# The last local pair of a hybrid encoder kernel: where the last weight strips are split, when V is turned, and in which order the output projection gets Y

## The chip, the cores and the metric

The kernel runs on one core of a Trainium2 chip. The metric is the device time of one execution in microseconds (us), the median of several runs. Engines: TensorE (PE, with its weight loads shown apart as PEld), VectorE (DVE), ScalarE (ACT), GpSimd (POOL), and SyncE (SP), which here only issues DMAs. ACT issues some DMAs too.

## The reference

A trunk of two layers on x of 1 x 1024 x 1024 float32. The part that matters here is the mixer of layer 0: 16 heads, 8 of dilated window attention (A) and 8 of two-dimensional neighbourhood attention (B), whose outputs are joined and projected.

```python
def even_mixer(h, w_in, w_out, rpb):
    proj = (h @ w_in).astype(jnp.float32)
    qa, ka, va, qb, kb, vb = jnp.split(proj, cuts, axis=-1)
    ya = dilated_mixture_attention(heads(qa), heads(ka), heads(va))
    yb = neighborhood_attention(heads(qb), heads(kb), heads(vb), rpb)
    y = jnp.concatenate([ya, yb], axis=1).transpose(0, 2, 1, 3).reshape(B, T, W_A + W_B)
    return y.astype(h.dtype) @ w_out
...
x = x + even_mixer(rmsnorm(x, a0_norm), a0_w_in, a0_w_out, a0_rpb)
x = x + swiglu(rmsnorm(x, g), wg, wu, wd)
```

After it come a SwiGLU block, a layer with differential attention, another SwiGLU block and a last RMSNorm.

## The kernel before, in words

Everything is kept transposed: 8 chunks of 128 features by 1024 tokens. Each float32 operand of a product is split into a high part in fp32r and a low part (what is left), and a product is three matmuls: high by high, high by low, low by high. The high part is a copy on ACT, the low part a subtraction on DVE (POOL for keys and queries).

Layer 0's mixer runs head pair by head pair, P = 0 to 7; pairs 0 to 3 are of kind A and are called near and far below, pairs 4 to 7 are local (kind B). P = 7 is the last local pair. A pair is 8 tiles of 128 queries, n = 0 to 7. In a tile PE computes the scores of the next tile (`qk`, L2462), DVE adds the bias and takes the minimum (`ttr`, L1760), ACT takes the exponential of each of the pair's two heads (`exp`, L1141), PE turns the exponentials (`turn`, L2501), ACT and DVE write the two parts of what was turned (`hi` L1182, `lo` L1835), and PE multiplies them by V (`pv`, L2545) in every second tile. ACT and DVE bring that product to Y (`y_copy` L1231, `y_add` L1844). In the gaps of these steps PE computes the projections of the pair ahead (`fill`, L2381). For P = 7 there is nothing ahead, and the only fill is its own V (second half, in tile 0). `evac` (L1715) scales it into FS, `tv` (L2395) turns V in two batches, and `vhi` (L1175) and `vlo` (L1738) write its parts.

The weights come in strips of 128 columns, in two halves x = 0 and 1, by a DMA from `wstrips` into WR. `w_split` makes the high part on ACT (L1036) and the low part on DVE (L1601) into a slot of WS. WR has one buffer for each half, so SP loads half x of strip w only when the semaphore `w_lo` says that the low part of half x of strip w - 1 is written:

```python
e.wait_ge(S["w_lo"], 2 * w + x - 1)
e.dma_start(WR[:, x, :], wstrips[w - (W_ATTN[1] - STRIPS) * layer, x]).then_inc(S[f"raw_full{x}"], 16)
```

Strips 24 and 25 hold the first two column blocks of the output projection. During P = 7 both are split: `w + 3` is strip 24 and `w + 4` is strip 25 (w is 21).

The order of work is written out by hand on each engine: the tables `splits(P)`, `turned_v`, `Y_AT`, `Y_LOW_AT` and `Y_ORDER` tell in which tile a step stands, and each engine takes its instructions in that order. `Y_ORDER[0]` is the order in which the output projection takes the 8 chunks of Y; the chunk in place i is item i. `y_high` (L1287, ACT) and `y_low` (L1982, DVE) make the parts of an item; `op_item(0, i)` (L2296 to L2298, PE) is 12 matmuls on it, for two column blocks. PE takes the items in this order: turn (7, 7, head 0), item 0, turn (7, 7, head 1), item 1, pv, item 2, pv, item 3, 16 small matmuls (L2657), items 4 to 7.

The chunks come from different places. Chunks 0 to 3 (pairs of kind A) are merged on POOL from two branches: `merge_start` (L931) multiplies MY by the weights MA, `merge_rest` multiplies MZ by a second MA (L940) and adds it to MY (L944). The merge of chunk 3 happens during P = 7. Chunks 4, 5 and 6 are loaded and then scaled on POOL by `y_scale` (L973), after the merge in POOL's order; `ymul_done` counts them. SP's queue from the end of the attention on is, in order: both halves of strip 25 (L570), the second MA (`merge_second(3)`, L607), chunk 2 (L629), chunks 4 and 5 (L682), the scales of chunks 4 and 5 (YQ, L588), chunk 6 (L688), the scales of chunk 6 (L588), the store of merged chunk 3 (L633), its load (L629), then x (L574).

Of the kernel before, what the change touches and what calls it, by code (L numbers as in the profile page):

```python
# [20 lines left out]
KC = D // 128  # L21
# [4 lines left out]
NQ = T // 128  # L26
# [61 lines left out]
def build(nc, x_in, wstrips, wdown, gains, subln, lams, ali_a, ali_c, tab_b, out):  # L88
# [197 lines left out]
    def late(P):  # L286

        return P >= 4
# [200 lines left out]
    def splits(P):  # L489

        if P < 3:
            return {1: (4, P % 2, 6), 3: (5, 1 - P % 2, 8), 5: (6, P % 2, 10)}
        if kind_of(P) == "B":
            slot = strip_of(P, 0) % 2
            return {0: (3, 0, 4)} if P == 7 else {0: (3, 1 - slot, 4), 1: (4, slot, 6), 4: (5, 1 - slot, 8)}
        if P == 15:
            return {1: (3, 0, 5), 3: (4, 1, 6)}
        if P == 3:
            return {0: (4, 1, 6), 3: (5, 0, 8)}
        return {1: (3, 0, 5), 2: (4, 1, 6), 5: (5, 0, 8)}  # L500

    def turned_v(P, n):

        if P == 0 and n < 2:
            return ([(0, 0), (0, 1)], [(0, 2), (0, 3)]) if n == 0 else ([(0, 4), (1, 0)], [(1, 1)])
        if 3 <= P < 8:
            return ([(P, 0)], [(P, 1)]) if late(P) and n == 1 else ([], [])
        if late(P):
            first, second = {0: ([], [0]), 1: ([1], [])}.get(n, ([], []))
            return [(P, b) for b in first], [(P, b) for b in second]  # L510
        first, second = {1: ([0], [1]), 3: ([2], [3]), 5: ([4], [])}.get(n, ([], []))
        return [(P + 1, b) for b in first], [(P + 1, b) for b in second]

    Y_AT = {2: 0, 3: 1, 4: 2, 5: 3, 6: 4, 7: 5}
    Y_LOW_AT = {3: [0], 5: [1], 7: [2, 3]}
    SQUARED_AT = {2: [0, 1], 3: [2], 4: [3, 4], 5: [5, 6]}
    Y_ORDER = [[0, 1, 2, 4, 3, 5, 6, 7], list(range(KC))]

    def at_slots(P, n, m, kind, half):

# [508 lines left out]
    def act_program(e):  # L1029
# [276 lines left out]
        def attention_mixed():  # L1306
            begin(0)
            for P, n, after, last, more in order(0):
# [3 lines left out]
                    kq_high(*v)  # L1312
                if n == 7 and 1 <= P <= 4:
                    weights_exp(P - 1)
                if P == 7 and n == 6:
                    w_split(w + 4, 1, 0, ("fill_done", 6 * P + 6))
                if last:
                    y_copy(*last, 0, kind_of(last[0]))
                hi(P, n, 0, kind)
# [5 lines left out]
                for v in middle(P, n):  # L1325
                    if v[1] >= 2 and late_scores:
                        kq_high(*v)
                if after:
                    exp(*after, 0, kind_of(after[0]))
                for v in middle(P, n):  # L1330
                    if v[1] >= 2 and not late_scores:
                        kq_high(*v)
                for v in first:
                    vhi(*v)
                if after and (kind == "A" or P == 7):
                    exp(*after, 1, kind_of(after[0]))
                if last:
# [258 lines left out]
    def dve_program(e):  # L1596
# [291 lines left out]
        def attention_mixed():  # L1888
            begin(0)
            for P, n, after, last, more in order(0):  # L1890
                kind, w = kind_of(P), strip_of(P, 0)
                first, second = turned_v(P, n)
                late_scores = kind == "A" and n == NQ - 1
                for v in evacuated(P, n):
                    if n != 1 or P not in (1, 2):
                        evac(*v)
                if n and lower_later(P, n - 1):
                    lo(P, n - 1, 1, kind)
                if late_scores:
                    lo(P, n, 0, kind)  # L1900
                    for v in middle(P, n):
                        evac(*v)
                for m in range(2):
                    if after:
                        ttr(*after, m)
                if P == 7 and n == 6:
                    w_split(w + 4, 1)
                if last:
                    y_add(*last, 0)
                if n < NQ - 1:  # L1910
                    lo(P, n, 0, kind)
                if not late_scores:
                    for v in middle(P, n):
                        evac(*v)
                if kind == "B" and n == NQ - 1:
                    lo(P, n, 0, kind)
                if P == 7:
                    for i in Y_LOW_AT.get(n, []):
                        y_low(0, Y_ORDER[0][i], i)
                for v in first:  # L1920
                    vlo(*v)
                if last:
                    y_add(*last, 1)
                if n == 0 and 2 <= P <= 5:
                    weights_last(P - 2)
                if P in (1, 2) and n == 0:
                    evac(P + 1, 0)
                if not lower_later(P, n):
                    lo(P, n, 1, kind)
                for v in second:  # L1930
                    vlo(*v)
                if n in splits(P):
                    w_split(w + splits(P)[n][0], splits(P)[n][1])
                if n == 6 and 1 <= P <= 4:
                    weights_first(P - 1)
                if n == NQ - 1 and P >= 4:
                    recip(P)
            y_low(0, Y_ORDER[0][4], 4)
            y_add(7, NQ - 1, 0)
            y_low(0, Y_ORDER[0][5], 5)  # L1940
            y_add(7, NQ - 1, 1)
            y_low(0, Y_ORDER[0][6], 6)

        def attention_diff():
            begin(1)
# [1029 lines left out]
```

## Time and profile before

| | us |
|---|---|
| median of 3 runs | 2536.93 (2536.89 to 2537.68) |
| the profiled execution's own time | 2532.99 |
| its span | 2531.0 |
| PE busy | 2502.5 (99%) |
| DVE busy | 1758.6 (69%) |
| ACT busy | 1155.8 (46%) |
| POOL busy | 413.7 (16%) |
| mean granted TensorE clock | 0.997 of full speed |

The profiled execution is 3.9 us under the median of the runs, so a change is worked out against the profiled execution, and its difference is put on the median. A view called the timeline lists instructions by start, merged where the same one repeats; "idle before <-releaser" is how long the engine had waited and for what. The last local pair runs from about 464.6 to 500.8 us of the span.

### The profile page before, as it was taken

Reading aid. Unit: us, or ns where it says so; the run is one execution under the profiler, and the core shown is the slowest. Engines: PE = TensorE matmul, PEld = TensorE weight load, DVE = VectorE, ACT = ScalarE, POOL = GpSimd, SP = SyncE. Lnnn points to the kernel's source line nnn. Section 1 sums busy time; section 2 is a strip of 40 time slices with the busy share of each in tenths; the row PEclk is TensorE's granted clock in tenths of the full one; section 3 lists DMA queues with packets and bytes.
Section 4 is the critical chain, followed back from the end, with each engine's and each line's share of the span. In section 5 each row is a group of like instructions: output and inputs, shape, how many; then the busy total and the mean of one; then the engine's idle time right before and its main releaser. Section 6 shows DMA issues by size and latency. Waiting matters only on the chain.

```text
span 2531.0 us, 34993 instructions
## 1 busy us (share of the span) xinstructions
PE 2502.5 (99%) x12931; PEld 2065.0 (82%) x12931; DVE 1758.6 (69%) x2647; ACT 1155.8 (46%) x2016; POOL 413.7 (16%) x320
## 2 busy tenths in 40 slices
PE   9999999899999999999999999999999999999998
PEld 7888777688888888888888888888888888888887
DVE  6556565656878878666577777777657878887654
ACT  6555554625333333444455455556343333334434
POOL 1001022400332333100000000000002333232001
PEclk9999999999999999999999999999999999999999
DMA  3222253633444444866211111111334444447764
GB/s 130 61 60 74 53 134 94 186 127 117 147 178 162 146 171 166 316 216 210 80 48 50 50 50 50 48 49 71 117 108 143 168 155 164 156 154 268 237 194 145
DMA packets 189171, 332.38 MB, mean 131 GB/s; under 512 B 59728, under 2 KB 67792, under 8 KB 180816
## 3 DMA queue, kind: packets, MB, share of 16 engines
q1 hardware_dynamic: 154208, 320.62, 37.5%
q10 hardware_dynamic: 34800, 9.60, 1.8%
q8 instruction: 101, 1.65, 0.3%
q14 instruction: 62, 0.51, 0.1%
HBM read 238.24 MB, written 91.91 MB: 130 GB/s over the span
## 4 chain that ended last, share of the span: by engine, by line
PE 93%; issue 2%; DVE 2%; ACT 1%; DMA 1%; SPq 1%; POOL 0%; ACTq 0%; POOLq 0%; DVEq 0%
PE PS L2381 20%; PE PS L2296 18%; PE PS L2297 18%; PE PS L2298 18%; PE PS L2545 4%; PE PS L2477 4%; PE PS L2501 3%; PE PS L2493 1%; PE PS L2448 1%; PE PS L2522 1%; PE PS L2395 1%; PE PS L2462 1%; PE PS L2304 1%; PE PS L2526 1%; PE PS L2438 0%
## 5 line engine op out<-in xcount | busy, mean ns | idle before, releaser
L2381 PE MATMUL PS<-HH,WS 128*128 128x512 f32 x1536 | 515.9, 402 | 3.5 <-DVE HL L1623 1.1
L2381 PEld LDWEIGHTS PS<-HH,WS 128*128 128x128 f32 x1536 | 285.5, 188 | 59.9 <-issue 1.6
L2381 PE MATMUL PS<-HL,WS 128*128 128x512 f32 x768 | 301.4, 393 | 0.0
L2097 DVE TENSOR_TENSOR SPLIT<-RAWI,SPLIT 128x1024 fp32r<-128x1024 f32 x154 | 194.2, 1265 | 149.9 <-ACT SPLIT L1450 149.9
L1450 ACT ACTIVATE SPLIT<-RAWI 128x1024 fp32r<-128x1024 f32 x154 | 162.9, 1060 | 205.7 <-PE PS L2298 152.2
L2296 PE MATMUL PS<-TH,WS 128*128 128x512 f32 x640 | 249.2, 389 | 2.3 <-ACT SIL L1442 2.3
L2298 PE MATMUL PS<-TH,WS 128*128 128x512 f32 x640 | 249.0, 389 | 0.0
L2297 PE MATMUL PS<-TL,WS 128*128 128x512 f32 x640 | 249.0, 389 | 0.0
L2296 PE MATMUL PS<-SPLIT 128*128 128x512 f32 x616 | 240.2, 390 | 0.0
L2298 PE MATMUL PS<-SPLIT 128*128 128x512 f32 x616 | 239.7, 389 | 0.0
L2297 PE MATMUL PS<-SPLIT 128*128 128x512 f32 x616 | 239.7, 389 | 0.0
L2296 PE MATMUL PS<-FH,WS 128*128 128x512 f32 x608 | 236.9, 390 | 0.0
L2298 PE MATMUL PS<-FH,WS 128*128 128x512 f32 x608 | 236.6, 389 | 0.0
L2297 PE MATMUL PS<-FL,WS 128*128 128x512 f32 x608 | 236.5, 389 | 0.0
L1424 ACT ACTIVATE WS<-WR 128x512 fp32r<-128x512 f32 x136 | 85.1, 629 | 242.0 <-PE PS L2298 116.6
L1760 DVE CUSTOM_DVE_ANT_0 PS<-PS,BIASC 128x1024 f32<-128x1024 f32 x128 | 154.2, 1246 | 24.4 <-PE PS L2477 23.3
L2381 PEld LDWEIGHTS PS<-HL,WS 128*128 128x128 f32 x768 | 145.0, 189 | 25.2
L2041 DVE TENSOR_TENSOR WS<-WR,WS 128x512 fp32r<-128x512 f32 x136 | 118.3, 871 | 61.1 <-ACT WS L1424 61.1
L2041 DVE TENSOR_TENSOR WS<-UR,WS 128x512 fp32r<-128x512 f32 x120 | 106.0, 884 | 71.5 <-ACT WS L1424 71.3
L1424 ACT ACTIVATE WS<-UR 128x512 fp32r<-128x512 f32 x120 | 75.8, 632 | 153.5 <-PE PS L2298 113.7
L2296 PEld LDWEIGHTS PS<-TH,WS 128*128 128x128 f32 x640 | 120.1, 188 | 28.1 <-ACT SIL L1442 3.2
L1145 ACT ACTIVATE EC<-PS,ST 128x1024 f32<-128x1024 f32 x128 | 141.2, 1114 | 3.8 <-DVE ST L1760 3.8
(274 smaller groups left out, 4969.8 us busy)
## 6 DMA issues: line engine op xcount, KB each, us to landing
WR<-wstrips SPq DMA_DIRECT2D x224, 256.0 KB, 2.7
RAWI<-ab_scratch SPq DMA_DIRECT2D x154, 256.0 KB, 4.2
ab_scratch<-SIL SPq DMA_DIRECT2D x132, 256.0 KB, 2.0
WD<-wdown SPq DMA_DIRECT2D x22, 1024.0 KB, 7.5
wd_scratch<-WD SPq DMA_DIRECT2D x22, 1024.0 KB, 3.9
RAWI<-wd_scratch SPq DMA_DIRECT2D x88, 256.0 KB, 3.3
UR<-wstrips SPq DMA_DIRECT2D x80, 256.0 KB, 3.3
RAWI<-wdown SPq DMA_DIRECT2D x66, 256.0 KB, 3.8
```

What stands on the lines that cost most here:

```text
L1145: e.activation(e_tile(kind, m, n)[:, 0:128 * nk], banks(S_BANK[m], 2)[:, 0:128 * nk], ACT.Exp, scale=-1.0, bias=ST[:, n % 2, m:m + 1], acc ...
L1424: e.activation(WS[:, slot, 0, :], src, ACT.Copy).then_inc(S["w_hi"], 1)
L1450: e.activation(SPLIT[m % 6][:, 0], RAWI[:, m % 4], ACT.Copy).then_inc(S["ihi"], 1)
L1760: e.tensor_tensor_reduce(out=s, in0=s, in1=(table if kind == "C" else table[:, m, :])[:, c:c + 128 * nk], scale=-1.0 if kind == "B" else 1 ...
L2041: e.tensor_tensor(WS[:, slot, 1, :], src, f(WS[:, slot, 0, :]), ALU.subtract).then_inc(S["w_lo"], 1)
L2097: e.tensor_tensor(SPLIT[m % 6][:, 1], RAWI[:, m % 4], f(SPLIT[m % 6][:, 0]), ALU.subtract).then_inc(S["ilo"], 1)
L2296: e.matmul(ps, wh, xh, start=start, stop=False, skip_group_check=on)
L2297: e.matmul(ps, wh, xl, start=False, stop=False, skip_group_check=on)
L2298: return e.matmul(ps, wl, xh, start=False, stop=stop, skip_group_check=on)
L2381: last = e.matmul(ps, wt, xt, start=g == 0, stop=g == 23)
L2477: last = e.matmul(PS[:, S_BANK[m] + c // 4, 0:wd], QS[r, a, q], KS[r, P % 2, b, k], start=i == 0, stop=i == 2)
L2545: last = e.matmul(PS[:, bank, lo_:hi_], v, p, start=i == 0, stop=i == len(todo) - 1)
```

## The change

It touches only P = 7 and what follows it. The split of strip 24 moves from the end of tile 0 to the end of tile 2, and that of strip 25 from the head of tile 6 to the end of tile 4. Both batches of V are turned in one go before the second head's turn of tile 1, and their high parts are made ahead of the exponentials. The low parts of items 0 and 1 move from tiles 3 and 5 to the ends of tiles 5 and 7; those of items 2 and 3 move from tile 7 to behind the pair. In `Y_ORDER` chunk 5 changes places with chunk 3: items 4 and 5 are now chunks 5 and 3.

```diff
@@ splits
-            return {0: (3, 0, 4)} if P == 7 else {0: (3, 1 - slot, 4), 1: (4, slot, 6), 4: (5, 1 - slot, 8)}
+            return {2: (3, 0, 4), 4: (4, 1, 6)} if P == 7 else {0: (3, 1 - slot, 4), 1: (4, slot, 6), 4: (5, 1 - slot, 8)}
@@ turned_v
         if 3 <= P < 8:
+            if P == 7:
+                return ([(P, 0), (P, 1)], []) if n == 1 else ([], [])
@@ tables
-    Y_LOW_AT = {3: [0], 5: [1], 7: [2, 3]}
+    Y_LOW_AT = {5: [0], 7: [1]}
-    Y_ORDER = [[0, 1, 2, 4, 3, 5, 6, 7], list(range(KC))]
+    Y_ORDER = [[0, 1, 2, 4, 5, 3, 6, 7], list(range(KC))]
@@ ACT, attention_mixed
-                if P == 7 and n == 6:
-                    w_split(w + 4, 1, 0, ("fill_done", 6 * P + 6))
...
+                if P == 7:
+                    for v in first:
+                        vhi(*v)
                 if after:
                     exp(*after, 0, kind_of(after[0]))
...
-                for v in first:
-                    vhi(*v)
+                if P < 7:
+                    for v in first:
+                        vhi(*v)
@@ DVE, attention_mixed
-                if P == 7 and n == 6:
-                    w_split(w + 4, 1)
...
-                if P == 7:
-                    for i in Y_LOW_AT.get(n, []):
-                        y_low(0, Y_ORDER[0][i], i)
...
                 if not lower_later(P, n):
                     lo(P, n, 1, kind)
+                if P == 7:
+                    for i in Y_LOW_AT.get(n, []):
+                        y_low(0, Y_ORDER[0][i], i)
...
+            y_low(0, Y_ORDER[0][2], 2)
+            y_low(0, Y_ORDER[0][3], 3)
+            y_add(7, NQ - 1, 0)
             y_low(0, Y_ORDER[0][4], 4)
-            y_add(7, NQ - 1, 0)
-            y_low(0, Y_ORDER[0][5], 5)
             y_add(7, NQ - 1, 1)
-            y_low(0, Y_ORDER[0][6], 6)
+            for i in (5, 6):
+                y_low(0, Y_ORDER[0][i], i)
```

SP's own order does not change. This is its queue behind the loads of strip 25, which wait for `w_lo`, that is for the split of strip 24 (before; the changed kernel has the same rows):

```order
L570 DMA WR<-wstrips 128x512 [waits w_lo] x2
L607 DMA MA<-a_scratch 64x1024 [waits mg_done]
L607 DMA MA<-a_scratch 64x1024
L629 DMA Y<-y_scratch 128x1024 [waits ym_out,fill_done]
L682 DMA Y<-y_scratch 128x1024 [waits y_out1,y_out0] x2
L588 DMA YQ<-l_scratch 64x1024 [waits rows_out]
```

What moved is the event that opens this queue: the DVE half of strip 24's split. ACT in tile 0 and the start of tile 1, before:

```order
L1182 ACTIVATE ATB<-PS 128x2x128 [waits pv_done,t_done]
L1256 DMA y_scratch<-YS 1024x1x16 [waits y_done] x2
L1036 ACTIVATE WS<-WR 128x512 [waits raw_full0,fill_done]
L1036 ACTIVATE WS<-WR 128x512 [waits raw_full1]
L1182 ACTIVATE ATB<-PS 128x3x128 [waits pv_done,t_done]
```

And ACT at the end of tile 2 in the changed kernel, where the split now stands behind item 0's high part:

```order
L1143 ACTIVATE E<-PS,ST 128x384 [waits t_done,ttr_done] x2
L1233 ACTIVATE YS<-PS 64x2x16x8 [waits y_out1,pv_done]
L1184 ACTIVATE ATB<-PS 128x3x128 [waits pv_done,t_done]
L1289 ACTIVATE HH<-YE 128x1024 [waits yl_full0,fill_done]
L1038 ACTIVATE WS<-WR 128x512 [waits raw_full0,fill_done]
L1038 ACTIVATE WS<-WR 128x512 [waits raw_full1]
```

The third place is DVE in tile 7 of the changed kernel. ATB rows are `lo`, HL rows are `y_low`; the first HL row is item 1:

```order
L1839 TENSOR_TENSOR ATB<-PS,ATB 128x2x128 [waits hi_done] x2
L1986 TENSOR_TENSOR HL<-YE,HH 128x1024 [waits yhi_done]
L1792 RECIPROCAL LR<-LS 128x16 [waits exp_done]
L1796 COPY BIAS<-LR 128x1024 [waits rec_done]
L1986 TENSOR_TENSOR HL<-Y,HH 128x1024 [waits yhi_done] x2
```

Before, item 1's low part stood in tile 5; now it stands behind `lo` of tile 7's second head.

## Rows read from the trace of the kernel before

**Rows 1.** The page: the chain of work that ended last, by engine.
```profile
PE 93%; issue 2%; DVE 2%; ACT 1%; DMA 1%; SPq 1%; POOL 0%; ACTq 0%; POOLq 0%; DVEq 0%
```
**Rows 2.** PE's waits, 512 to 900 us: waiter, releaser, total, times, longest.
```profile
PE PS L2296 <- ACT SIL L1442: 0.7, 1, 0.7
```
**Rows 3.** Windows: us, busy PE, PEld, DVE, ACT, POOL, PEclk, DMA share, GB/s.
```profile
470.00:476.00 6.00, 3.53 (x27) 2.44 (x26) 4.66 (x9) 3.69 (x10) 3.37 (x4) 1.00 1.07 324
476.00:482.00 6.00, 4.68 (x27) 3.91 (x28) 4.36 (x11) 4.19 (x11) 2.16 (x3) 0.73 1.01 319
...
494.00:500.00 6.00, 5.82 (x22) 4.73 (x22) 3.31 (x9) 3.52 (x10) 2.90 (x2) 0.57 0.45 160
```
**Rows 4.** Timeline, tiles 0 to 2: start, us, engine, line, operation.
```profile
470.20 1.15 ACT L1036 ACTIVATE WS<-WR 128x512 fp32r<-128x512 f32 x2 [0.81 <-PE PS L2381]
470.87 1.91 DVE L1601 TENSOR_TENSOR WS<-WR,WS 128x512 fp32r<-128x512 f32 x2 [1.02 <-ACT WS L1036]
472.71 0.68 DVE L1715 TENSOR_TENSOR FS<-PS,RSTD 128x512 f32<-128x512 f32 x1
473.44 0.65 PE L2395 MATMUL PS<-IDENT,FS 128*128 128x128 f32 x4 [2.05 <-DVE FS L1715]
477.32 0.92 PE L2545 MATMUL PS<-ATB,VS 128*128 128x256 f32 x6 [1.74 <-DVE VS L1738]
```
**Rows 5.** Timeline of SP, the queue behind strip 24.
```profile
471.68 1.46 SPq L570 DMA_DIRECT2D WR<-wstrips  x2
473.40 1.09 SPq L607 DMA_DIRECT2D MA<-a_scratch  x2
...
477.13 2.37 SPq L588 DMA_DIRECT2D YQ<-l_scratch  x4
```
**Rows 6.** Tile MA, its two issues at 473.4 us: time to landing.
```profile
DMA to landing us min/median/max: 4.3/5.1/5.8
```
**Rows 7.** Timeline of POOL: merges of two pairs and the first scaling.
```profile
457.48 3.32 POOL L944 TENSOR_TENSOR MY<-MY,MZ 128x256 f32<-128x256 f32 x4
...
479.84 3.33 POOL L940 TENSOR_TENSOR MZ<-MZ,MA 128x256 f32<-128x256 f32 x4 [6.47 <-DMA MA<-a_scratch]
483.12 4.30 POOL L944 TENSOR_TENSOR MY<-MY,MZ 128x256 f32<-128x256 f32 x4
487.37 4.70 POOL L973 TENSOR_TENSOR Y<-Y,YQ 128x1024 f32<-128x1024 f32 x2
```
**Rows 8.** Timeline of ACT and DVE: items 0 and 3, strip 25's split, tile 6.
```profile
481.12 1.05 ACT L1287 ACTIVATE HH<-YE 128x1024 fp32r<-128x1024 f32 x1
491.98 1.08 ACT L1287 ACTIVATE HH<-Y 128x1024 fp32r<-128x1024 f32 x1
492.92 1.17 ACT L1036 ACTIVATE WS<-WR 128x512 fp32r<-128x512 f32 x2
494.26 1.28 DVE L1601 TENSOR_TENSOR WS<-WR,WS 128x512 fp32r<-128x512 f32 x2
494.52 0.49 ACT L1182 ACTIVATE ATB<-PS 128x384 fp32r<-128x384 f32 x1
```
**Rows 9.** Timeline, tile 7 and the first items.
```profile
496.49 0.66 PE L2501 MATMUL PS<-IDENT,E 128*128 128x128 f32 x2 [0.18 <-DVE ATB L1835]
496.87 0.77 PE L2296 MATMUL PS<-HH,WS 128*128 128x512 f32 x1
...
500.79 0.38 PE L2501 MATMUL PS<-IDENT,E 128*128 128x128 f32 x2
500.93 0.48 PE L2296 MATMUL PS<-HH,WS 128*128 128x512 f32 x1
501.21 0.39 ACT L1182 ACTIVATE ATB<-PS 128x256 fp32r<-128x256 f32 x1 [0.65 <-PE PS L2501]
...
503.77 0.81 PE L2545 MATMUL PS<-ATB,VS 128*128 128x256 f32 x6
504.43 1.22 DVE L1982 TENSOR_TENSOR HL<-Y,HH 128x1024 fp32r<-128x1024 f32 x1
```

## The prediction

> **What bounds the kernel now.** I read the page first, then PE's waits behind the changed stretch, then that stretch in windows, and last its timeline engine by engine. The chain of work that ended last is 93% PE [rows 1], and from 512 to 900 us PE waits only once, 0.7 us [rows 2]. So PE is full from the output projection on, and what the change does to the moment when PE gets through the first items goes to the end one for one. Before that, PE is not full: from 470 to 476 it is busy 3.53 of 6 us and from 476 to 482 4.68, and the granted clock falls to 0.73 of full speed in the window at 476 and to 0.57 in that at 494 [rows 3]. Here the pair is bound by a ring of short steps on DVE, ACT and PE. A step on DVE or ACT that is moved into this ring costs its own length unless its engine is idle there, and one that is moved out gives it back.
>
> **V, the term that gains.** The split of strip 24 holds DVE from 470.87 to 472.78, and the evacuation of V starts only at 472.71, though ACT's wait shows that the last matmul of its fill ended at 470.20. PE waits 2.05 us for it, and 1.74 us more before the first product with V at 477.32 [rows 4]. Without the split the evacuation starts at 470.20. That alone is 472.71 - 470.20 = 2.5 us. Besides, ACT no longer puts an exponential and a high part of the turned scores (0.49 for such a one [rows 8], and I take the same for the exponential) between the two batches of V; of these 1.0 I take 0.8, since PE is at its own turn until about 471.2. The product with V comes at 474.0: **-3.3 us** at tile 2. The bounds are 2.5 and, if both waits of PE vanish, 3.8.
>
> **The two splits at the ends of tiles.** In tile 2 the split stands behind item 0's high part on ACT. Item 0 began at 481.12 [rows 8] and now begins at 481.12 - 3.3 = 477.8; it takes 1.05, the ACT half 1.15 [rows 4], the last DVE half ends some 0.7 to 1.0 later (0.67 from ACT's first start to DVE's, 1.28 for both at 494.26 [rows 4, 8]). So strip 24 is split at about 481.0 instead of 472.8. DVE first waits for ACT and then holds the next tile's minimum, so the ring also loses about 2.5 us here and as much in tile 4. Against it, strip 25's split leaves tile 6, where it cost 1.17 on ACT and 1.28 on DVE, about 2 us between item 3 and the turn of tile 7, and item 1's low part leaves tile 5. Up to item 3 on ACT the ring alone then arrives between 493 and 494, against 491.98 before [rows 8].
>
> **SP's queue, the term that decides.** The load of strip 25 waits for strip 24's low part, and behind it in SP's queue stand the second MA, chunks 2, 4, 5 and 6, their scales and the store of chunk 3. Before, strip 25 went out at 471.68 and MA at 473.40, right behind [rows 5]. Now strip 25 waits until about 480.4 and 481.0, and MA goes out at 481.0 + 0.6 = 481.6. It landed 6.44 us after its issue before (POOL starts at 479.84 [rows 5, 7]; the two halves took 4.3 to 5.8 each, with 0.5 between the issues [rows 6]). The DMA engines were full then (share 1.07 [rows 3]) and are emptier now; I take 6.0: 487.6. POOL then multiplies (3.33), adds (3.32 or 4.30, I take 3.8, since one of two such passes ran at each) and scales chunk 4 (half of 4.70) [rows 7]: 487.6 + 3.3 + 3.8 + 2.4 = **497.1**, where it was 487.37 + 2.35 = 489.7. The scales were issued 3.7 behind MA and had landed when POOL wanted them, 487.37 - 477.13 = 10.2 later [rows 5, 7]; now issued at 485.3, they land by 495.5, at the very worst 0.8 later than POOL wants them.
>
> Item 3 is chunk 4 in both kernels, and its high part stands on ACT at the end of tile 5, ahead of everything of tile 6. It had no wait at 491.98; now ACT stands until 497.1, **+5.1 us**. From item 3 to the turn of tile 7 it took 496.49 - 491.98 = 4.5 us [rows 8, 9]; with the split out, I count 0.95 + 0.4 + 1.1 = 2.5 (item 3's high part 491.98 to 492.92; a copy of Y; a high part of 0.49, its low part and the hand-over to PE). So the turn starts at 499.6 instead of 496.49, **+3.1 us**. The same blocked queue delays chunk 3, but by its order the chunk is now item 5, over 10 us later: nothing. The bounds of this term: MA landing 4.8 to 6.4 after its issue, the split 1 us earlier or 1 us later, the addition at 3.32 or 4.30. Chunk 4 then comes between 494.4 and 499.0, and the term is +0.4 to +5.0.
>
> Here stands the skill's rule on shared ports. The split took 1.91 us on DVE at 470.87 and 1.28 at 494.26 [rows 4, 8]; POOL was at work beside the first and mostly idle beside the second. The Trainium skill (SBUF — State Buffer, "SBUF: two separate sides") says that DVE and GpSimd share a port pair for instructions with two SBUF inputs, that it is an exclusive lock, and that the other engine blocks meanwhile; the trace agrees in sign. By that rule POOL's merge, which now lies beside a whole split and a low part of Y on DVE, would take up to 2.5 us more than 3.32, and the sum would be some 2 us higher.
>
> **Item 0.** It took 500.79 - 496.87 = 3.92 us, where item 1 took 503.77 - 500.93 = 2.84 [rows 9]: the granted clock was at its lower level, 1.2 GHz, for the first part of it, and at 2.4 GHz for the rest (0.57 on average from 494 to 500 [rows 3]). Now PE is idle for some 4 us ahead of item 0, from the last turn of tile 6 on, so it starts at the lower level as well. At that level throughout it would take twice 2.84 at the most, 5.7. I take 4.4 between 3.9 and 5.7, nearer to the row at hand: **+0.5 us**.
>
> **The low part of item 1.** The old kernel went from the turn at 500.79 to item 1 at 500.93 [rows 9]. Now item 1's low part is behind `lo` of the same turn: turn to high part 0.42, 0.39 for it, about 0.45 for the low part and the hand-over, 1.22 for item 1's low part (and 0.06 to PE) [rows 9]: 2.54 instead of 0.14, **+2.4 us**. Nothing covers it: PE's next instruction is item 1. The low parts of items 2 and 3 then have item 1's 2.84 us and a product as cover against a reciprocal of 16 columns, one copy and 1.22 for the first of them, and cost nothing; if that cover were gone, item 2 would wait 1.22 more. Order of Y: 0.
>
> **Sum.** 3.1 + 0.5 + 2.4 = +6.0 us. On the profiled execution 2532.99 that is 2539.0; its own time is 3.9 under the median, so for the median 2536.93 + 6.0 = **2542.9**. With the bounds: 0.4 + 0 + 2.4 = +2.8 to 5.0 + 1.8 + 2.4 = +9.2.
>
> **The rivals.**
> *The queue's delay is hidden.* If MA lands early and the ring arrives at item 3 no earlier than chunk 4, tile 7 starts where it did (gains and losses in the ring about cancel) and only item 1's stall is left: +2.4, 2539.3. For it: the ring reaches item 3 at 493 to 494 by itself. Against: even the low bound of chunk 4 is 494.4. Chance 0.16.
> *The clock stays low.* PE idles some 4 us ahead of item 0 and 2.4 us again ahead of item 1. If the clock is still at 1.2 GHz through both, item 0 costs up to 5.7 (+1.8) and item 1 5.7 - 2.84 = 2.8 more: 3.1 + 1.8 + 2.4 + 2.8 = +10.1, 2547.0. For it: in the window at 494 it was low most of the time though PE was busy 5.82 of 6 us [rows 3]; against: it had risen again before item 0 was through. The Trainium skill (TensorE: Matmul & The Clock Gate, Part 1) has it that the clock is halved unless activity holds it up, and the fall at 476, behind the window in which PE was busy for 3.53 of 6 us [rows 3], agrees. Chance 0.14.
> *Faster: the ring keeps what V gives.* If the splits at the ends of tiles fall into idle time of ACT and DVE, and POOL's chain fits in before ACT wants chunk 4, then 3.3 for V, 1.2 for the split out of tile 6 and 1.9 for item 1's low part out of tile 5 stand against 2.4: -4.0, 2532.9. It decides if chunk 4 is scaled by about 489, which needs MA issued before 474. For it: DVE and ACT are busy only 4.4 and 4.2 of 6 us at 476 [rows 3]. Against: `w_lo` opens SP's queue, and it comes in tile 2. Chance 0.15.
> That the change would not do what it says is excluded: the order of all engines shows it.
>
> **How the numbers follow.** The forecast has 0.55, the rivals 0.16, 0.14 and 0.15. The range takes in the forecast, the hidden queue (down to 2537) and the low clock (2547.0, and half a us for its bounds), and leaves the gain out. 0.2% is 5.1 us, about what a measurement of this kernel can tell from no change. Of the forecast's 0.55 some 0.39 lies above +5.1, and all of the low clock's 0.14: slower 0.53. The hidden queue's 0.16, the rest of the forecast and most of the gain lie within: 0.42. Faster 0.05.
>
> **What would show it.** In the changed profile: PE's wait ahead of V's transposes gone and the first product near 474; L572 of SP near 480.5 and MA near 481.6; POOL's second multiplication starting near 487.6; ACT idle 3 us or more before item 3's copy (L1289) with POOL as releaser; turn of tile 7 near 499.6; PE idle 2.4 us ahead of item 1, released by DVE's L1986. I am wrong if ACT finds chunk 4 ready, or if the turn of tile 7 starts before 496.

## The result, and the profile after

| | before | after |
|---|---|---|
| median, runs side by side | 2535.25 us (20 runs, 2530.84 to 2538.29) | 2540.14 us (20 runs, 2535.16 to 2544.87) |
| ratio, 95% interval | 1 | 1.0021 [1.0014, 1.0028] |
| the profiled execution's own time | 2532.99 us | 2541.42 us |
| its span | 2531.0 us | 2539.4 us |

The change costs 0.0021 x 2535 = 5.3 us (3.5 to 7.1). The forecast was +6.0 and 2542.9. The two profiled executions differ by 8.4 us, more than the medians: that of before lies 2.3 under its median, that of after 1.3 over its own. So the size of the loss is taken from the ratio, and the profile tells where it arises. Line numbers from the diff on are 2 to 4 higher in the changed kernel (L2296 is L2300, L2501 L2505, L2545 L2549, L1287 L1289, L1601 L1605, L1982 L1986).

The page of the changed kernel, the chain by engine, is close to that of [rows 1]:

```profile
PE 94%; issue 2%; DVE 1%; DMA 1%; ACT 1%; SPq 1%; POOL 0%; ACTq 0%; POOLq 0%; DVEq 0%
```

PE's waits from 464 to 900 us, changed kernel (waiter, releaser, total, times, longest):

```profile
PE PS L2549 <- issue: 5.2, 1, 5.2
PE PS L2505 <- DVE ATB L1839: 2.7, 3, 1.8
PE PS L2549 <- DVE ATB L1839: 2.5, 1, 2.5
PE PS L2300 <- DVE HL L1986: 2.1, 1, 2.1
...
PE PS L2549 <- DVE VS L1742: 0.5, 1, 0.5
```

Before, the same view had 2.0 us for FS, 1.7 for VS and waits of at most 1.3 for ATB. The waits for V are down from 3.8 to 0.5 us, and in their place stand 5.2, 2.5, 1.8 and 2.1. The same stretch in windows (columns as in [rows 3]):

```profile
470.00:476.00 6.00, 5.47 (x42) 4.15 (x41) 4.89 (x13) 3.02 (x8) 2.80 (x4) 1.00 0.86 231
476.00:482.00 6.00, 3.54 (x27) 2.19 (x25) 3.73 (x9) 5.37 (x13) 0.00 (x0) 1.00 0.00 0
```

PE is ahead in the first window, 5.47 us busy instead of 3.53 [rows 3]; then it falls back. POOL is idle and no byte moves from 476 to 482, while SP stands at its wait. SP and POOL in the changed kernel show it (timeline):

```profile
481.44 0.93 SPq L572 DMA_DIRECT2D WR<-wstrips  x2
482.42 1.09 SPq L609 DMA_DIRECT2D MA<-a_scratch  x2
483.61 0.53 SPq L631 DMA_DIRECT2D Y<-y_scratch  x1
...
489.46 3.31 POOL L942 TENSOR_TENSOR MZ<-MZ,MA 128x256 f32<-128x256 f32 x4 [16.23 <-DMA MA<-a_scratch]
492.71 4.19 POOL L946 TENSOR_TENSOR MY<-MY,MZ 128x256 f32<-128x256 f32 x4
496.97 8.12 POOL L975 TENSOR_TENSOR Y<-Y,YQ 128x1024 f32<-128x1024 f32 x3
```

The answering rows of ACT and DVE (timeline), changed kernel:

```profile
476.28 0.38 ACT L1233 ACTIVATE YS<-PS 64x256 f32<-64x256 f32 x1 [1.42 <-DMA y_scratch<-YS]
...
479.12 1.05 ACT L1289 ACTIVATE HH<-YE 128x1024 fp32r<-128x1024 f32 x1
...
480.72 1.29 DVE L1605 TENSOR_TENSOR WS<-WR,WS 128x512 fp32r<-128x512 f32 x2 [0.91 <-ACT WS L1038]
490.31 1.06 ACT L1289 ACTIVATE HH<-Y 128x1024 fp32r<-128x1024 f32 x1 [1.20 <-DMA Y<-y_scratch]
491.92 2.64 DVE L1605 TENSOR_TENSOR WS<-WR,WS 128x512 fp32r<-128x512 f32 x2 [2.22 <-ACT WS L1038]
497.25 3.17 DVE L1986 TENSOR_TENSOR HL<-YE,HH 128x1024 fp32r<-128x1024 f32 x1
499.38 1.06 ACT L1289 ACTIVATE HH<-Y 128x1024 fp32r<-128x1024 f32 x1 [2.63 <-POOL Y L975]
507.91 1.22 DVE L1986 TENSOR_TENSOR HL<-YE,HH 128x1024 fp32r<-128x1024 f32 x1
```

ACT's first copy of a product waited 1.42 us for the store of YS that was still under way; before, the product with V came 3 us later and found the store done. Strip 25's split took 2.64 us and item 0's low part 3.17, both beside POOL; the same low part of item 1 took 1.22 with POOL idle. ACT waited 2.63 us for chunk 4. PE in the same kernel:

```profile
474.25 0.92 PE L2549 MATMUL PS<-ATB,VS 128*128 128x256 f32 x6 [0.53 <-DVE VS L1742]
496.13 1.94 PE L2549 MATMUL PS<-ATB,VS 128*128 128x256 f32 x8 [5.21 <-issue]
502.09 0.41 PE L2505 MATMUL PS<-IDENT,E 128*128 128x128 f32 x2 [1.82 <-DVE ATB L1839]
502.32 0.47 PE L2300 MATMUL PS<-HH,WS 128*128 128x512 f32 x1
506.74 0.38 PE L2505 MATMUL PS<-IDENT,E 128*128 128x128 f32 x2
509.18 0.50 PE L2300 MATMUL PS<-HH,WS 128*128 128x512 f32 x1 [2.06 <-DVE HL L1986]
```

The row at 496.13 says "issue". It can only start once the low part of the turned scores is written, which DVE does from 495.48 to 496.03, behind the split at 491.92 and the two minima: it is DVE's wait.

Measured from SP's issue of YE (468.60 before, 469.01 after) up to PE's 16 small matmuls (510.68 and 520.52), the stretch grew from 42.1 to 51.5 us: +9.4. Of these, 5.2 arise up to the turn of tile 7 (33.1 after the issue instead of 27.9), 0.5 in item 0, 2.3 ahead of item 1 (2.44 instead of 0.14) and 1.6 in item 1, which took 513.62 - 509.18 = 4.44 us instead of 2.84 (item 0 starts 0.15 sooner behind its turn, which gives the 9.4). From the 16 small matmuls to the end it is 2018.9 us where it was 2020.3: PE waited 1.6 us for ACT (L1442) once in the kernel before, between 1900 and 2000 us, and did not in the changed one. With the 0.4 by which YE is late already, 0.4 + 9.4 - 1.4 = 8.4 us is the difference of the two spans. That end took 2018.9 to 2021.6 in the thirteen traces, so a pair of traces can differ by up to 2.7 us there alone.

What led to the turn of tile 7 is told by the chain of waits, here in order of time (start, us, what), behind item 0's high part at 479.12:

```profile
480.72 1.30 DVE WS L1605 x2
...
483.61 6.68 DMA Y<-y_scratch
...
491.92 2.64 DVE WS L1605 x2
...
497.34 3.09 DVE HL L1986
```

The split of strip 24, then SP's queue (chunk 2 goes out right behind MA, lands 6.7 us later, and is item 2 on ACT), then the split of strip 25, then item 0's low part. ACT's wait for chunk 4 (POOL's L975) is not in this chain, but it ties with it: item 3 at 499.38 leads to a high part that ends at 501.35, and DVE comes to the matching low part at 501.41.

### The profile page after: what moved, and what is told of

Its sections match the earlier page's. It is cut to its first block, busy times and chain, and to the rows that moved or that the text cites. A ratio compares the mean times of both kernels' runs of the same rounds, so it can differ in the third digit from the quotient of the medians.

```text
span 2539.4 us, 34993 instructions
## 1 busy us (share of the span) xinstructions
PE 2505.5 (99%) x12931; PEld 2067.8 (81%) x12931; DVE 1762.2 (69%) x2647; ACT 1155.0 (45%) x2016; POOL 414.9 (16%) x320
## 4 chain that ended last, share of the span: by engine, by line
PE 94%; issue 2%; DVE 1%; DMA 1%; ACT 1%; SPq 1%; POOL 0%; ACTq 0%; POOLq 0%; DVEq 0%
PE PS L2385 20%; PE PS L2300 18%; PE PS L2302 18%; PE PS L2301 18%; PE PS L2549 4%; PE PS L2481 4%; PE PS L2505 3%; PE PS L2497 1%; PE PS L2452 1%; PE PS L2526 1%; PE PS L2399 1%; PE PS L2308 1%; PE PS L2466 1%; PE PS L2530 1%; PE PS L2442 0%
## 5 line engine op out<-in xcount | busy, mean ns | idle before, releaser
L2300 PE MATMUL PS<-TH,WS 128*128 128x512 f32 x640 | 249.1, 389 | 0.9 <-ACT SIL L1446 0.9
L2300 PE MATMUL PS<-SPLIT 128*128 128x512 f32 x616 | 240.2, 390 | 0.0
L2300 PE MATMUL PS<-FH,WS 128*128 128x512 f32 x608 | 236.9, 390 | 0.0
L1764 DVE CUSTOM_DVE_ANT_0 PS<-PS,BIASC 128x1024 f32<-128x1024 f32 x128 | 154.3, 1246 | 24.4 <-PE PS L2481 23.4
L2300 PEld LDWEIGHTS PS<-TH,WS 128*128 128x128 f32 x640 | 120.1, 188 | 26.3 <-ACT SIL L1446 1.3
```

Source lines behind the costliest of these rows:

```text
L1764: e.tensor_tensor_reduce(out=s, in0=s, in1=(table if kind == "C" else table[:, m, :])[:, c:c + 128 * nk], scale=-1.0 if kind == "B" else 1 ...
L2300: e.matmul(ps, wh, xh, start=start, stop=False, skip_group_check=on)
```

## The experiments

Two theories. **Queue and place** (mine): the loss comes from SP's queue, opened late by strip 24's split, from the two splits in the ring, and from item 1's low part. **Rivals**: only item 1's stall and the clock matter, the queue being hidden; or V's gain never was there. Eleven kernels ran. Each ratio is to runs of the kernel before, made beside it on the same chip. The changed kernel itself was not run again in these batches (e1 to e4 on one chip, e5 to e11 on another), so a comparison with it goes by two ratios, each with its interval. The last column is the profiled execution's own time.

| kernel | median / before | ratio, 95% | profiled |
|---|---|---|---|
| SP's loads freed (e1) | 2539.43 / 2536.80 | 1.0015 [1.0006, 1.0024] | 2537.86 |
| item 1's low part early (e2) | 2538.16 / 2536.80 | 1.0010 [1.0001, 1.0019] | 2537.40 |
| both (e3) | 2535.01 / 2536.80 | 0.9999 [0.9990, 1.0008] | 2536.33 |
| strip 24's split back in tile 0 (e4) | 2539.00 / 2536.80 | 1.0016 [1.0007, 1.0025] | 2540.00 |
| e3, and strip 25's split back in tile 6 (e5) | 2535.14 / 2535.16 | 1.0000 [0.9991, 1.0009] | 2535.72 |
| before, with the changed order of Y (e6) | 2535.26 / 2535.16 | 0.9999 [0.9990, 1.0008] | 2537.22 |
| before, with V first (e7) | 2531.80 / 2535.16 | 0.9988 [0.9979, 0.9997] | 2531.52 |
| every step placed anew (e8) | 2531.56 / 2535.16 | 0.9988 [0.9979, 0.9997] | 2530.09 |
| e4, POOL's scaling in pieces (e9) | 2537.57 / 2536.06 | 1.0008 [0.9999, 1.0017] | 2537.57 |
| e8, POOL's scaling in pieces (e10) | 2530.82 / 2536.06 | 0.9985 [0.9976, 0.9994] | 2531.57 |
| before, with SP's queue opened late (e11) | 2543.98 / 2536.06 | 1.0031 [1.0019, 1.0043] | 2547.31 |

### Taking the terms away: e1, e2, e3

e1 is the changed kernel with one edit on SP: the loads of strip 25, which hold the queue, go out behind the scales of chunks 4 and 5.

```diff
-            raw(W_OUT[layer] + 1, layer)
+            if layer:
+                raw(W_OUT[layer] + 1, layer)
...
                 spread_sums(5)
+                raw(W_OUT[0] + 1, 0)
                 for m in range(2):
```

> The changed kernel with one thing different: SP issues both halves of strip 25 behind the scales of chunks 4 and 5, not ahead of the second MA. All splits stay where the change put them. Queue theory (SP's queue, opened late by strip 24's split, is what costs most): MA goes out near 474 again, POOL's second multiplication starts near 480, ACT has no wait ahead of items 2 and 3, the turn of tile 7 starts about 3 to 5 us earlier than in the changed kernel; about 1 to 3 us over the kernel before, near 2537.5. Rival, the ring theory (the splits at the ends of tiles cost by themselves, the queue is hidden behind them): turn of tile 7 within 1 us of the changed kernel, time 4 to 6 us over the kernel before.

Timeline of POOL and SP in e1:

```profile
473.88 1.09 SPq L609 DMA_DIRECT2D MA<-a_scratch  x2
478.70 4.29 POOL L944 TENSOR_TENSOR MZ<-MZ,MA 128x256 f32<-128x256 f32 x4 [4.85 <-DMA MA<-a_scratch]
486.27 4.71 POOL L977 TENSOR_TENSOR Y<-Y,YQ 128x1024 f32<-128x1024 f32 x2
```

MA goes out 8.5 us earlier, chunk 4 is scaled by 488.6 instead of 499.3, and ACT's waits ahead of items 2 and 3 are gone. The turn ahead of item 0 is at 497.6 in its profile: 28.6 us behind the issue of YE where it was 33.1. But the ratio fell only from 1.0021 to 1.0015, 1.5 us, within the intervals. Taken alone, this edit does not show its price in the median; the comparison of e3 with e2 below does.

e2 is the changed kernel with item 1's low part ahead of the last `lo`, and item 0's ahead of that of tile 5:

```diff
+                if P == 7 and n == 7:
+                    y_low(0, Y_ORDER[0][1], 1)
                 if not lower_later(P, n):
                     lo(P, n, 1, kind)
-                if P == 7:
-                    for i in Y_LOW_AT.get(n, []):
-                        y_low(0, Y_ORDER[0][i], i)
+                if P == 7 and n == 5:
+                    y_low(0, Y_ORDER[0][0], 0)
```

> The changed kernel with only the low part of item 1 moved ahead of the low part of tile 7's second head on DVE. Theory: PE no longer waits 2.1 us ahead of item 1, and the item runs at the full clock: 2.3 us less than the changed kernel, up to 4 with the clock; 1 to 3 us over the kernel before. If instead PE would have waited there for something else anyway (or the clock does not depend on it), less than 1 us is gained.

PE in e2: turn (7, 7, head 1), item 1, and pv behind it:

```profile
504.79 0.38 PE L2506 MATMUL PS<-IDENT,E 128*128 128x128 f32 x2
504.93 0.47 PE L2301 MATMUL PS<-HH,WS 128*128 128x512 f32 x1
...
507.78 0.81 PE L2550 MATMUL PS<-ATB,VS 128*128 128x256 f32 x6
```

The wait is gone, 0.14 us as before the change, and item 1 takes 2.85 again: the slow matmuls of item 1 came with PE's idle time ahead of it. All thirteen traces agree: in the four kernels that keep the wait of 2.06 us (the changed one, e1, e4, e9) item 1 took 4.30 to 4.45 us, in the other nine 2.83 to 2.87. The ratio fell by 0.0011, 2.8 us, against the 2.4 I had counted for the stall; the intervals touch.

e3 makes both edits.

> Both of these edits together: SP free and item 1's low part early. If the two terms are the whole loss: within 1.5 us of the kernel before, on either side. If the splits at the ends of tiles cost more than V gives, it stays 2 us or more over it.

It is back at the time of the kernel before: -0.0022, 5.6 us, all of the loss. Singly the edits gave 1.5 and 2.8. The sum of singles is within the intervals of the joint effect, so whether they help each other is not told by these runs. The prices of the two terms are best read inside this batch, eleven runs each: e3's median is 3.1 us under e2's (0.6 to 5.4, resampling the runs), which is SP's queue with item 1 mended, and 4.4 under e1's (2.0 to 6.1), which is item 1's low part with the queue mended. The second is more than the 2.4 counted, and fits the wait of 2.3 and the 1.5 to 1.6 of slow matmuls behind it. It also says that the splits at the ends of tiles, which e3 keeps, cost about what V gives, give or take 2.5 us; in e3's trace the turn of tile 7 is 30.3 us behind the issue of YE, 2.4 later than before, and item 0 took 2.85 us instead of 3.92.

### Where the splits stand: e4, e5, e9

e4 is the changed kernel with strip 24's split back where it was. SP's queue then opens early by itself.

```diff
-            return {2: (3, 0, 4), 4: (4, 1, 6)} if P == 7
+            return {0: (3, 0, 4), 4: (4, 1, 6)} if P == 7
```

> The changed kernel with only the split of strip 24 back at the end of tile 0, all else as changed. Queue theory: SP's queue opens at 472 as before, chunk 4 is in time, PE waits 2 us for V's evacuation again, item 1's stall stays: about 2 us over the kernel before. Ring theory says the same split costs 2.5 in tile 2 and 3.3 in tile 0, so that the time would be 0 to 1 us over the changed kernel's if the queue did not matter.

The queue is early (MA at 474.37) and item 3 has its chunk at 496.92, yet the ratio is 1.0016, 4.1 us over the kernel before where 2 had been expected. Most of V's gain is given back, since the evacuation stands behind the split again (PE waits 2.1 us for FS, and the first product with V comes 7.5 us behind the issue of YE: 5.2 in the changed kernel, 8.7 before). And DVE in e4 (timeline, with POOL beside it and PE behind it) has this:

```profile
489.19 5.11 POOL L975 TENSOR_TENSOR Y<-Y,YQ 128x1024 f32<-128x1024 f32 x2 [1.06 <-DMA YQ<-l_scratch]
490.27 4.59 DVE L1605 TENSOR_TENSOR WS<-WR,WS 128x512 fp32r<-128x512 f32 x2 [0.91 <-ACT WS L1038]
496.41 1.94 PE L2549 MATMUL PS<-ATB,VS 128*128 128x256 f32 x8 [5.84 <-issue]
```

The split of strip 25 took 4.59 us instead of 1.28 [rows 8]: it fell together with two of POOL's scalings, which took 5.11 us for the two instead of 4.70. e9 is e4 with those scalings cut into pieces of 256 columns, to see whether POOL's instructions are the cause:

```diff
-            e.tensor_tensor(Y[:, k, :], Y[:, k, :], YQ[:, k, :], ALU.mult).then_inc(S["ymul_done"], 1)
+            for c in range(0, T, T // 4):
+                last = e.tensor_tensor(Y[:, k, c:c + T // 4], Y[:, k, c:c + T // 4], YQ[:, k, c:c + T // 4], ALU.mult)
+            last.then_inc(S["ymul_done"], 1)
```

> The fourth run's kernel (strip 24's split back in tile 0, the rest as changed) with POOL's scaling of chunks 4, 5 and 6 in four pieces of 256 columns each instead of one instruction of 1024. There the DVE halves of strip 25's split took 4.6 us beside POOL's scaling, where 1.3 is usual. If a DVE instruction that reads two operands from SBUF has to stand until POOL's running instruction is over, the pieces (0.6 each) let it through: the split takes 1.3 to 2.6, PE's wait of 5.8 behind it shrinks by 2 to 3, and the time falls by 1 to 3 us against the fourth run (1.0016 of before). If the two slow each other by sharing a rate, the split stays over 3.5.

The same three rows in e9:

```profile
487.67 6.41 POOL L976 TENSOR_TENSOR Y<-Y,YQ 128x256 f32<-128x256 f32 x8 [0.18 <-DMA YQ<-l_scratch]
489.93 2.20 DVE L1607 TENSOR_TENSOR WS<-WR,WS 128x512 fp32r<-128x512 f32 x2 [0.91 <-ACT WS L1040]
493.70 1.94 PE L2551 MATMUL PS<-ATB,VS 128*128 128x256 f32 x8 [3.46 <-issue]
```

The split fell to 2.20 and PE's wait from 5.84 to 3.46. POOL paid 6.41 for two chunks instead of 4.70, with time to spare. The ratio fell by 0.0008, 2 us, with intervals that overlap, so the gain in time is not shown; the shorter split is, in one trace.

e5 is e3 with strip 25's split back at the head of tile 6.

```diff
-            return {2: (3, 0, 4), 4: (4, 1, 6)} if P == 7
+            return {2: (3, 0, 4)} if P == 7
...
+                if P == 7 and n == 6:
+                    w_split(w + 4, 1, 0, ("fill_done", 6 * P + 6))
                 if last:
                     y_copy(*last, 0, kind_of(last[0]))
...
+                if P == 7 and n == 6:
+                    w_split(w + 4, 1)
                 if last:
                     y_add(*last, 0)
```

> The kernel with SP free and item 1's low part early (the third run), with strip 25's split moved back to the head of tile 6 as well; strip 24's stays at the end of tile 2. If a split at the end of a tile costs by its place (DVE waits for ACT's high part of Y and half of the split, then stands ahead of the next tile's minimum), this gives 1 to 2.5 us over the third run: 1 to 2 us under the kernel before. If tile 4 is as good a place as tile 6, no change against the third run (within 0.5 us of the kernel before).

1.0000 against e3's 0.9999: tile 4 or tile 6 makes no difference that these runs can tell. Its profile shows 4.00 us of wait ahead of the turn of tile 7 (499.02) where e3 has 0.30 (499.66), and both turns are some 30 us behind the issue of YE (30.0 and 30.3): in these two traces the cost only stands in another tile.

### From the side of before: e6, e7, e11

e6 puts only the order of Y into the kernel before: `Y_ORDER = [[0, 1, 2, 4, 5, 3, 6, 7], ...]`.

> The kernel before with only the order of Y's chunks changed (5 ahead of 3). ACT no longer waits 2.4 us for chunk 3 in tile 6, but PE never waited for that: within 0.5 us of the kernel before. A rival in which this wait did reach PE through tile 7's high parts would give 0.5 to 2 us less.

No difference in the median (0.9999), as the zero in the sum had it. Its profiled execution is 2.0 us over its median, its stretch from YE's issue to the 16 small matmuls is 45.3 us where the kernel before has 42.1, and there again a split met a scaling on POOL:

```profile
494.77 2.35 POOL L973 TENSOR_TENSOR Y<-Y,YQ 128x1024 f32<-128x1024 f32 x1 [2.01 <-DMA YQ<-l_scratch]
494.95 3.32 DVE L1601 TENSOR_TENSOR WS<-WR,WS 128x512 fp32r<-128x512 f32 x2
499.22 0.66 PE L2501 MATMUL PS<-IDENT,E 128*128 128x128 f32 x2 [3.37 <-DVE ATB L1835]
```

e7 puts V's part of the change into the kernel before, and nothing that opens the queue late: V in one go, its high parts ahead of the exponentials, ACT's half of strip 24 in tile 0, and DVE's half behind V's low parts in tile 1, with e1's edit on SP besides.

```diff
+            if P == 7:
+                return ([(P, 0), (P, 1)], []) if n == 1 else ([], [])
...
                 for v in first:
                     vlo(*v)
+                if P == 7 and n == 1:
+                    w_split(w + 3, 0)
...
-                if n in splits(P):
+                if n in splits(P) and P < 7:
                     w_split(w + splits(P)[n][0], splits(P)[n][1])
```

> The kernel before with V's part of the change alone (both batches turned in one go, their high parts ahead of the exponentials), the DVE half of strip 24's split directly behind V's low parts in tile 1 instead of ahead of V's evacuation, and strip 25's load behind the scales in SP's queue. V's gain by itself: the first product with V near 474 instead of 477.3, and of its 3.3 us, less about 0.6 to 1.3 for the split in tile 1, 2 to 3 us reach the end: 2534.5 where the kernel before has its 2537. If the ring takes it back before tile 7 (ACT being the bound from tile 2 on), under 1 us.

ACT and PE in e7 (strip 24's low part runs on DVE at 473.64, 1.28 us):

```profile
478.24 1.05 ACT L1291 ACTIVATE HH<-YE 128x1024 fp32r<-128x1024 f32 x1
494.30 0.66 PE L2511 MATMUL PS<-IDENT,E 128*128 128x128 f32 x2 [1.16 <-DVE ATB L1843]
```

Item 0's high part comes at 478.24 instead of 481.12 [rows 8] and the turn of tile 7 at 494.30 instead of 496.49 [rows 9]. The ratio is 0.9988, -3.0 us (0.8 to 5.3) on the interval. The earlier product is there in the trace, against the rival that V's gain never was; that all of the 3.0 is V's is not shown, since the place of strip 24's low part and e1's edit on SP went with it. ACT's copy of the first product waits for the store of YS here too, 1.00 us, so that V's 3.3 us are not all to be had.

e11 tests the other half: the kernel before, with nothing changed but that SP's loads of strip 25 also wait for the low part of the turned scores in tile 2.

```diff
+            if layer == 0:
+                e.wait_ge(S["lo_done"], 1 + t_count(7, 2, 1, "B"))
             raw(W_OUT[layer] + 1, layer)
```

> The kernel before with nothing moved but SP's loads of strip 25, which also wait for tile 2's last lower part (near 482 us). This is the queue term alone, with the ring as before. Queue theory: MA lands near 488, chunk 4 is scaled near 497 to 499 instead of 489.7, and ACT, which wants it at 492, waits 5 to 7 us; the turn of tile 7 is 4 to 6 us late and chunk 3 (item 4 here, read on ACT in tile 6) adds up to 6 us more on ACT and item 4: 4 to 10 us over the kernel before. If the ring has slack there, under 2.

SP, POOL, DVE (strip 25's split) and PE in e11:

```profile
486.39 1.09 SPq L607 DMA_DIRECT2D MA<-a_scratch  x2
492.92 3.31 POOL L942 TENSOR_TENSOR MZ<-MZ,MA 128x256 f32<-128x256 f32 x4 [14.47 <-DMA MA<-a_scratch]
504.39 3.97 DVE L1603 TENSOR_TENSOR WS<-WR,WS 128x512 fp32r<-128x512 f32 x2 [5.84 <-ACT WS L1038]
509.30 0.66 PE L2503 MATMUL PS<-IDENT,E 128*128 128x128 f32 x2 [8.84 <-DVE ATB L1837]
```

+0.0031, 7.9 us (4.8 to 10.9): one wait on SP, which computes nothing, costs about as much as the whole change or more (the intervals overlap). This profiled execution is 3.3 us over its median, and was 3.8 us late already at the issue of YE (472.39 instead of 468.60), ahead of the edit, most of it by a longer wait of PE in the first 300 us. Counted from that issue MA goes out 9.2 us later than before, the turn of tile 7 comes 9.0 later and the 16 small matmuls 9.9. So the queue is not hidden in the old arrangement; that it is not in the changed one is told by e3 against e2, and by e1's trace. The two prices, 7.9 here and 3.1 there, are of different arrangements: here strip 25's split still stands between item 3 and the turn, and chunk 3 is item 4. Which of the two makes the difference is not tested.

### A better version: e8, e10

e8 keeps V as changed, the changed order of Y, and e3's two edits, and places the splits anew: ACT's half of strip 24 at the end of tile 0 and DVE's half behind V's low parts in tile 1; strip 25 in tile 6, on ACT behind the exponentials, on DVE behind the first `lo`.

```diff
-            return {2: (3, 0, 4), 4: (4, 1, 6)} if P == 7
+            return {0: (3, 0, 4)} if P == 7
...
                 if n < NQ - 1:
                     lo(P, n, 0, kind)
+                if P == 7 and n == 6:
+                    w_split(w + 4, 1)
```

> A version meant to beat both: V as in the changed kernel, ACT's half of strip 24's split in tile 0 and DVE's behind V's low parts in tile 1, SP free, the changed order of Y, low parts of Y as changed but item 1's ahead of the last lower part of tile 7, and strip 25's split in tile 6 behind the exponentials (ACT) and behind the first head's lower part (DVE). If all my terms add up (V 3.3, item 1's low part out of tile 5 1.5, strip 25's split off the path of tile 6 1.0, no loss from the queue): 4 to 5 us under the kernel before. If only V counts: 2 to 3 under it.

The turn of tile 7 is at 493.84, 24.4 us behind the issue of YE and the earliest of all by that measure, and the ratio is e7's, 0.9988: what the other places add to e7 doesn't show in the time, and the 4 to 5 us of the better expectation are not reached. e10 adds e9's pieces on POOL.

> The eighth run's kernel (all placed) with POOL's scaling in four pieces. In its profile no DVE instruction took over 2.1 us for lack of the port, so little is left to gain: 0 to 1 us under the eighth run (0.9988 of before); up to 2 if in other executions than the profiled one the split meets the scaling.

Strip 25's split on DVE in e10 (without POOL beside it, 1.29), and PE's turn of tile 7:

```profile
493.64 0.41 PE L2516 MATMUL PS<-IDENT,E 128*128 128x128 f32 x2 [1.52 <-DVE ATB L1845]
493.98 1.29 DVE L1611 TENSOR_TENSOR WS<-WR,WS 128x512 fp32r<-128x512 f32 x2 [0.48 <-ACT WS L1042]
```

0.9985, -3.8 us (1.5 to 6.1). It has the lowest ratio of the eleven kernels; the intervals don't tell it apart from e7 and e8.

## Why the prediction was right

**V, -3.3.** Right at its place: the first product with V came at 474.25 where I had 474.0. What the sum of the ring had missed stands right behind it: ACT's copy of that product waited 1.42 us for the store of YS. e7, which has V's part with two other moves, is 3.0 us under the kernel before.

**The two splits, 2.5 each in the ring.** Right in place: strip 24 was split from 480.72 to 482.01 where I had 480.4 and 481.0, which with item 0's high part at 479.12 instead of 477.8 puts the ring 1 us behind my count, and the wait for the store accounts for it. Strip 25's was under-priced, as DVE took 2.64 for it beside POOL's merge. e3 shows the balance: with queue and item 1 mended, what is left of gains and losses is zero within 2.5 us.

**SP's queue.** The mechanism is as predicted, each size came out larger: strip 25 out at 481.44, MA at 482.42 (predicted 481.6), its second half landed 6.4 us behind its own issue, POOL at 489.46 (487.6, so 7.0 behind the first issue and not 6.0), the addition 4.19 (3.8), chunk 4 ready at 499.3 (497.1). ACT waited for it, released by POOL's L975, but for 2.63 us and not the 3 or more that I had named as a sign, since it came later itself: it was done with the step before at 496.75, where I had the ring at 493 to 494. Of these 3 us 1.2 are the wait for chunk 2 and 1.4 the slow split of strip 25. What I had not seen is that chunk 2 stands in the same queue: item 2 waited 1.20 us for it, and by the chain it was this, through strip 25's split, that led to the turn, together with item 0's low part. From item 3 to the turn I had counted 2.5 us, and it took 2.7. So the term "the turn starts 3.1 later" was 5.2 to 5.6 in the profiled execution, beyond the upper bound of 5.0. In the medians the queue costs 3.1 us (0.6 to 5.4, e3 against e2), which is the size predicted, and 7.9 in the old arrangement (e11).

**Item 0, +0.5.** 4.42 us; I had 4.4, but this is luck. PE was idle 1.8 us ahead of the turn and not 4, item 0 began at the full clock, and the clock fell to half within 0.6 us and stayed there to about 506.0 (the first row below). In e1 and e3 the same item took 2.85 us at the full clock.

**Item 1's low part, +2.4.** 2.44 us from the turn to item 1, where I had 2.54.

**The clock rival, in part.** Item 1 took 4.44 instead of 2.84 us, +1.6 of the 2.8 this rival had. These are windows (columns as in [rows 3]) of items 0 and 1 in the changed kernel, then of item 1 in e2:

```profile
502.90:506.00 3.10, 3.10 (x9) 2.34 (x8) 1.20 (x3) 1.50 (x3) 2.34 (x2) 0.50 0.36 102
509.80:512.90 3.10, 3.10 (x9) 2.33 (x9) 2.49 (x3) 0.00 (x0) 0.00 (x0) 0.50 1.01 425
...
504.90:507.80 2.90, 2.90 (x16) 2.38 (x15) 2.14 (x4) 2.28 (x3) 0.00 (x0) 1.00 0.53 141
```

The granted clock was 0.50, the lower level, up to the ninth of item 1's twelve matmuls, which took 0.63 us each; in e2, without the idle time ahead, it was 1.00 and they took 0.39. All four traces with this wait have the slow item 1, so its 1.6 us belonged inside the forecast. Item 1's low part then costs 3.9 us and not 2.4.

**Order of Y, 0.** Right, by e6.

**The ports.** The Trainium skill (SBUF — State Buffer, "SBUF: two separate sides") has DVE, in an instruction with two SBUF inputs, and GpSimd block each other for whole instructions. The prediction gave +2 by it and kept it out of the sum. The rows agree in direction: 2.64 for 1.29, 3.17 for 1.22, 4.59 in e4, and 2.20 in e9 with shorter instructions on POOL, which is how a lock held for whole instructions would look. A sum by that rule would have been +8, nearer to the profiled pair (+8.4) and further from the medians (+5.3).

So the sum of +6.0 stands within the measured 3.5 to 7.1, and both mechanisms that it is made of are shown. That it comes within 1 us of the ratio is in part luck: for the stretch the profiled pair has +9.4, over the upper bound of 9.2: 5.2 + 0.5 + 2.3 + 1.6, less 0.2 between turn and item 0. The missing 3.4 are 2.1 of the ring and the queue up to the turn and 1.6 of the clock. Against them stands the base: the profiled execution of the kernel before was a fast one, 2.3 us under its median, and e6, which has the same median, shows its stretch with 3.2 us more. How they divide over typical executions is open, since only one execution of each kernel has a trace.

## What to carry to other kernels

Before a step is moved that gives a buffer free, read the queue of the DMA issuer that waits for it: everything behind the wait is moved as well, and here that was a load for a third engine, three steps away from the edit. Read the stores too: what comes earlier can find a buffer whose store is still under way. Where an instruction goes off a gap and into a ring of short steps, count it there at full length, and at more if it reads two SBUF operands while POOL computes; long POOL instructions nearby may be worth cutting (e9's shorter split; a gain in time was not shown). And an engine's idle time ahead of full work can cost more than its own length, as ahead of item 1: 2.3 us of wait and 1.6 of slow matmuls. A gain that is real, like V's, is kept by moving only what stands in its way (e7), not by moving its neighbour to where it blocks something else.

## What was not expected of the hardware

A DVE split of two instructions, 1.28 us with POOL idle, took up to 4.6 us beside POOL, and the duration went with the length of POOL's instructions: 4.59 and 3.97 beside two scalings of about 2.4 us (e4, e11), 3.32 beside one of them (e6), 2.64 beside additions of about 1.05, 2.20 beside pieces of about 0.8 (e9). Each is one trace, and a split that only touches POOL's work took less (1.47 in e1). Two subtractions of 0.64 us each can thus cost a chain 3.3 us more. Whether such a meeting happens is a matter of half a microsecond (in e6 the scaling began first, at 494.77, and the split at 494.95 took 3.32; before, the split began first, at 494.26, took 1.28, and the scaling that began at 495.02 took 2.75 instead of 2.37). That could be why executions of one kernel spread over 7 to 10 us here, but no run tests it. What the record does show is that the spread goes with the granted clock: of the changed kernel's 20 runs the fastest, 2535.16 us, has a mean of 0.997 and the slowest, 2544.87, one of 0.993, and over all 20 a time longer by 2 us goes with a mean lower by 0.001. Which of the two is the cause is not told by these runs, since a wait can bring the lower clock, as item 1 shows.
